# Where the norms of an encoder trunk round their tiles: the shift moved behind the rounding

## The edit

For all eight tiles ScalarE forms xh from the scaled tile with the shift as bias, as it did for the even tiles. The shift of x itself becomes a function of its own, on ScalarE for the even tiles and on VectorE for the odd ones. On both engines it comes one tile later in the program, and it waits until xh of its tile is done (it overwrites what xh is formed from). VectorE's shift of tile 7 stands behind its tile 7 with nothing in between. The `low_of_x` of an odd tile waits for `x_dve` as well. ScalarE's plain copy for the odd tiles goes away.

```
 def low_of_x(n, q, tiles):             # GpSimd
     pool.wait_ge(xh_done, KD * g + k + 1)
     if n and k in BY_ACT:
         pool.wait_ge(x_act, len(BY_ACT) * (g - SEQS) + upto(BY_ACT, k))
+    elif n:
+        pool.wait_ge(x_dve, len(BY_DVE) * (g - SEQS) + upto(BY_DVE, k))

 def tile(q, k):                        # ScalarE
-    if k in BY_ACT or not more:
-        act.wait_ge(scaled, KD * m + k + 1)
-        if more:
-            act.activation(h_k, x_k, ACT.Identity, bias=b).then_inc(xh_done, 1)
-            act.wait_ge(xh_done, KD * (m + SEQS) + k + 1)
-        act.activation(x_k, x_k, ACT.Identity, bias=b).then_inc(x_act, 1)
-    elif more:
-        act.wait_ge(x_dve, len(BY_DVE) * m + upto(BY_DVE, k))
-        act.activation(h_k, x_k, ACT.Copy).then_inc(xh_done, 1)
+    act.wait_ge(scaled, KD * m + k + 1)
+    if more:
+        act.activation(h_k, x_k, ACT.Identity, bias=b).then_inc(xh_done, 1)
+    else:
+        act.activation(x_k, x_k, ACT.Identity, bias=b).then_inc(x_act, 1)
+
+def shift(q, k):                       # ScalarE
+    m, x_k = SEQS * ln + q, x[:, k, part(q)]
+    act.wait_ge(xh_done, KD * (m + SEQS) + k + 1)
+    act.activation(x_k, x_k, ACT.Identity, bias=vc("ln_b", ln * KD + k)).then_inc(x_act, 1)

 for k in range(KD):                    # ScalarE, q = 0 (q = 1 without the lines after the shift)
     tile(0, k)
+    if more and k - 1 in BY_ACT:
+        shift(0, k - 1)
     if k == 0:
         last(1)
...
 def tile(q, k):                        # VectorE
     dve.scalar_tensor_tensor(x_k, x_k, vc("ln_g", ...), ps[:, VAR_BANK[q], part(q)], ...).then_inc(scaled, 1)
-    if k in BY_DVE and more:
-        dve.wait_ge(scaled, KD * m + k + 1)
+
+def shift(q, k):                       # VectorE
+    if more:
+        m, x_k = SEQS * ln + q, x[:, k, part(q)]
+        dve.wait_ge(xh_done, KD * (m + SEQS) + k + 1)
         dve.scalar_tensor_tensor(x_k, x_k, vc("ln_b", ln * KD + k), zero, ALU.add, ALU.add).then_inc(x_dve, 1)

     tile(0, k)                         # VectorE, q = 0
     if k == 0:
         last(1)
+    if k - 1 in BY_DVE:
+        shift(0, k - 1)
     if k == 5:
         variance(1)
+shift(0, KD - 1)
 for k in range(own_):
     sub(1, k)
...
     tile(1, k)                         # VectorE, q = 1
+    if k - 1 in BY_DVE:
+        shift(1, k - 1)
     if k == LOW_DVE[0] + 2:
         low(1, LOW_DVE[0])
+shift(1, KD - 1)
 low(1, LOW_DVE[1])
```

More of the change, by code:

```diff
@@ L2474, in low_of_x @@
                     dve.wait_ge(x_act, len(BY_ACT) * (g - SEQS) + upto(BY_ACT, k))
+                elif n:
+                    dve.wait_ge(x_dve, len(BY_DVE) * (g - SEQS) + upto(BY_DVE, k))
                 dve.tensor_tensor(xl[:, k, part(q)], x[:, k, part(q)], xh[:, k, part(q)].bitcast(F32),
```

## What the kernel has to compute

```
def layer_norm(x, g, b):
    mu = jnp.mean(x, axis=-1, keepdims=True)
    var = jnp.mean(jnp.square(x - mu), axis=-1, keepdims=True)
    return (x - mu) * lax.rsqrt(var + LN_EPS) * g + b

x = layer_norm(ALPHA * x + 0.5 * swiglu_ffn(x, ...), ln_g[l, 0], ln_b[l, 0])
x = layer_norm(ALPHA * x + mix(x), ln_g[l, 1], ln_b[l, 1])
x = layer_norm(ALPHA * x + 0.5 * swiglu_ffn(x, ...), ln_g[l, 2], ln_b[l, 2])
```

## Where the time went without the edit

| | |
|---|---|
| median of the runs | 2367.24 us (2366.89 to 2369.07) |
| profiled execution | 2367.52 us, span 2365.7 us |
| TensorE busy | 2340.5 us, 99% |
| VectorE busy | 1701.5 us, 72% |
| ScalarE busy | 1157.2 us, 49% |
| GpSimd busy | 592.3 us, 25% |
| granted TensorE clock, mean | 0.998 of full speed |

### Profiler output for the unedited kernel

One profiled execution on the slowest core, in us unless ns is written; L12 is line 12 of the kernel. 1 busy time (PEld: TensorE's weight loads), 2 busy tenths in 40 slices (PEclk: granted clock), 3 DMA queues, 4 the chain that ended last, 5 costly groups with the idle time before them and its releaser, 6 DMA issues.

```text
span 2365.7 us, 40265 instructions
## 1 busy us (share of the span) xinstructions
PE 2340.5 (99%) x15948; PEld 2055.4 (87%) x15948; DVE 1701.5 (72%) x2228; ACT 1157.2 (49%) x1664; POOL 592.3 (25%) x310
## 2 busy tenths in 40 slices
PE   9999999999999999999999999999999999999998
PEld 8989987777788989989989988888888888998997
DVE  7818768998779728769728665798987547962857
ACT  5525537985446525536525534455554334552543
POOL 2040044001241030141030144333333334013013
PEclk9999999999999999999999999999999999999999
DMA  5333232232123333223333323222222222333332
GB/s 172 101 108 101 88 114 78 80 87 72 54 88 101 95 109 108 91 88 112 94 99 108 98 98 91 81 72 81 81 81 72 80 77 85 108 94 110 110 98 73
DMA packets 64720, 220.98 MB, mean 93 GB/s; under 512 B 11066, under 2 KB 15674, under 8 KB 64414
## 3 DMA queue, kind: packets, MB, share of 16 engines
q1 hardware_dynamic: 64542, 218.47, 29.8%
HBM read 216.35 MB, written 2.10 MB: 92 GB/s over the span
## 4 chain that ended last, share of the span: by engine, by line
PE 87%; DVE 9%; ACT 1%; issue 1%; POOL 1%; DMA 0%; SPq 0%; ACTq 0%; DVEq 0%
PE ps L735 13%; PE ps L737 13%; PE ps L736 13%; PE ps L920 11%; PE ps L921 11%; PE ps L919 11%; PE ps L717 2%; PE ps L723 2%; PE ps L718 2%; DVE sb_x L2433 1%; PE ps L1374 1%; DVE sb_wl L2567 1%; DVE sb_x L2425 1%; DVE sb_x L2437 1%; PE ps L1433 1%
## 5 line engine op out<-in xcount | busy, mean ns | idle before, releaser
L621 POOL TENSOR_TENSOR sb_low<-sb_src,sb_hi 128x1408 fp32r<-128x1408 f32 x60 | 194.9, 3249 | 1086.3 <-ACT sb_hi L1551 1086.2
L621 POOL TENSOR_TENSOR sb_wl<-sb_raw,sb_wh 128x1024 fp32r<-128x1024 f32 x114 | 284.9, 2499 | 518.6 <-ACT sb_wh L1551 494.8
L2242 DVE TENSOR_TENSOR sb_low<-sb_src,sb_hi 128x1024 fp32r<-128x1024 f32 (+1 forms) x304 | 329.5, 1091 | 71.7 <-ACT sb_hi L1615 60.8
L1615 ACT ACTIVATE sb_hi<-sb_src 128x1024 fp32r<-128x1024 f32 (+1 forms) x304 | 286.1, 947 | 186.0 <-PE ps L921 100.4
L919 PE MATMUL ps<-sb_tt,sb_hi 128*128 128x256 f32 x1216 | 344.1, 283 | 0.0
L920 PE MATMUL ps<-sb_tt,sb_low 128*128 128x256 f32 x1216 | 344.1, 283 | 0.0
L921 PE MATMUL ps<-sb_tt,sb_hi 128*128 128x256 f32 x1216 | 344.1, 283 | 0.0
L1551 ACT ACTIVATE sb_wh<-sb_raw 128x1024 fp32r<-128x1024 f32 x139 | 147.0, 1058 | 253.5 <-PE ps L737 222.2
L920 PE MATMUL ps<-sb_xh,sb_low 128*128 128x256 f32 x912 | 258.1, 283 | 0.0
L921 PE MATMUL ps<-sb_xl,sb_hi 128*128 128x256 f32 x912 | 258.1, 283 | 0.0
L919 PE MATMUL ps<-sb_xh,sb_hi 128*128 128x256 f32 x912 | 258.1, 283 | 0.0
(11 more groups left out here) (419 smaller groups left out, 5116.4 us busy)
## 6 DMA issues: line engine op xcount, KB each, us to landing
sb_src<-w_s SPq DMA_DIRECT2D x76, 768.0 KB, 4.3
sb_src<-w_out SPq DMA_DIRECT2D x64, 704.0 KB, 4.1
sb_raw<-w_od SPq DMA_DIRECT2D x80, 512.0 KB, 3.6
sb_raw<-w_ev SPq DMA_DIRECT2D x40, 512.0 KB, 3.7
sb_src<-w_s SPq DMA_DIRECT2D x76, 256.0 KB, 2.9
sb_src<-w_in SPq DMA_DIRECT2D x16, 512.0 KB, 3.6
sb_raw<-w_evo SPq DMA_DIRECT2D x8, 512.0 KB, 3.6
sb_raw<-w_odo SPq DMA_DIRECT2D x8, 512.0 KB, 3.7
```

Source lines behind the costliest of these rows:

```text
L621: pool.tensor_tensor(sl.wl[:, 0:n], sl.raw[:, 0:n], sl.wh[:, 0:n].bitcast(F32), ALU.subtract).then_inc(lo_done, 1)
L1615: act.activation(hi[:, lo_:hi_at, :], groups(i)[g], ACT.Copy).then_inc(hi_s[g], 1)
L2242: dve.tensor_tensor(low[:, a_:b_, :], groups(i)[g], hi[:, a_:b_, :].bitcast(F32), ALU.subtract).then_inc(lo_s[g], 1)
```

## Forecast, written ahead of the run

TensorE was busy 99%, but in five norms the chain ran along VectorE, whose stream was taken to set the time. 4 x 1.58 + 1.45 = 7.8 us took 2367.5 to 2375.3, median 2375; range 2369 to 2380.

## On the chip

About level: a run takes 0.41% more time than it did.

The kernel after takes 2377.57 us (median of five runs, 2376.43 to 2379.88) against 2367.24 before (2366.79 to 2369.07, five runs): a ratio of 1.0041, with a 95% interval of 1.0031 to 1.0052, which is 7 to 12 us. The change makes the kernel slower, by 0.4%. The profiled executions stand at 2376.43 and 2367.52, 8.9 apart.

What follows compares the result with a forecast made beforehand.

Steps and rivals of the forecast that it cites:

- longer still: Rival: GpSimd's xl slowed by 0.3 us and GpSimd late to wake, 2.2 us for a norm, 2378 us; chance 0.07.
- Part 1: ScalarE in the norms: odd tiles' copies become Identities, 0.42 against 0.34 us, hidden by VectorE's longer pair: no cost.
- Part 2: In the norms VectorE's shifts wait for ScalarE's xh, 1.05 us from tile start; pairs take 1.45, subtractions begin 0.85 late.
- Part 3: At a norm's end ScalarE's shift 6 stands behind xh 7; GpSimd's xl 6 reaches TensorE 1.6 or 1.5 us late.
- 1.58 for a norm: The added time in us forecast for each of the norms 2, 3, 4 and 5.
- Part 4: The norms one by one: 1.58 us more for each of norms 2 to 5, 1.45 for norm 1.
- the 0.3 is no term of the sum: VectorE's xl 7 slowed by 0.3 us beside GpSimd adds nothing, as TensorE needs it only after the later xl 6.
- VectorE doesn't wait: Rival: xh is done in time, so VectorE's shifts in the norms start at once; faster, 2362 us; chance 0.09.
- xl 6 is on time: Rival: GpSimd catches up, only xh of tile 7 counts, 5 x 0.93 = 4.7 us, 2371.9 us; chance 0.12.
- hidden: Rival: some later wait of a stage absorbs the norms' delay, no change, 2367 us; chance 0.06.

Runs made afterwards that it cites:

- e5: Kernel before, with xh of the odd tiles formed by an Identity with bias instead of a Copy: 2367.83 us, ratio 1.0001.
- e3: Kernel after, with two of the second sequence's subtractions moved ahead of VectorE's shift of tile 7 of the first sequence: 2374.17 us, ratio 1.0028.
- e4: Kernel after, with VectorE's shifts of tiles 1 and 3 one tile later still: 2377.85 us, ratio 1.004.
- e7_shift6_held: Kernel after, second sequence: ScalarE's shift of tile 6 ahead of its tile 7, GpSimd held until VectorE's xl of tile 7 is done: 2374.51 us.
- e2: Kernel after, with ScalarE's shift of tile 6 of the second sequence moved ahead of its tile 7: 2381.44 us, ratio 1.0056.
- e9: Kernel before, with VectorE's xl of tile 4 of the second sequence moved behind the shift of tile 7: 2366.14 us, ratio 0.9994.
- e1: Kernel before, with only ScalarE's shift of an even tile coming one tile later: 2380.32 us, ratio 1.0049.

## Afterwards

### Why the prediction was right

The direction, the two mechanisms and, nearly, the size were right: 7.8 forecast, 8.98 in the norms and 10.3 by the medians. The median, 2377.57, lies 0.6 above the 2373 to 2377 of my forecast and inside the range. It is nearer to the 2378 of "longer still" than to my 2375, but that rival is not what happened: GpSimd's xl 6 takes 0.73 in the norms shown, as alone, and starts 0.13 after ScalarE's shift (1082.22 to 1082.35).

- **Part 1** stands: e5.
- **Part 2** stands, a little too large for q = 0. The round trip shows in the pairs of 1.45 and in the waits of 0.2 and 0.6. The subtractions are 0.73 late, not 0.85. That it reaches the end of the norm is shown by e3.
- **Part 3** stands: the chain leaves the norm through shift 6 and xl 6, and TensorE waits 0.42 for GpSimd. From tile 0 of q = 1, xl 6 starts after 727.99 - 721.27 = 6.72 (6.84 forecast) and TensorE has it after 7.50; with GpSimd's signal at 0.05 instead of the 0.14 taken for it, that is 0.2 earlier than forecast. My expectation that the idle time ahead of xh 7 would grow from 0.5 to 1.4 failed: it is 0.57, 0.32, 1.15, 0.33 and 0.32 in the five norms, since TensorE spends the delay at earlier tiles. The 1.58 for a norm is no sum of its rows either; they give 1.62 with the slow signal and 1.52 with the quick one.
- **Part 4** holds the step that failed: "the 0.3 is no term of the sum". Xl 7 is the last part that TensorE waits for, by the rows. In the second norm it ends at 729.00, and the next matmul starts at 729.28, 0.51 behind that of xl 6, where in the unbroken run of before it was two of the steps of 0.12, 0.24. These 0.27 made up for the two terms that I had too large (0.12 and 0.2), which is luck, so that the norms 2, 4 and 5 came out at 1.66, 1.54 and 1.63 against 1.58. In the first norm nothing made up for it: xl 7 ends at 376.36 where it ended at 374.65, 1.71 late and not 1.45; it starts 1.50 later and takes 0.94, not 0.73.
- **The third norm** is the other 0.8, and xl 4 is where it arises. It has 0.34 of idle time ahead of it and then takes 0.90, not 0.42, beside a GpSimd xl that began 0.13 ahead of it. So tile 7 starts 1080.80 - 1074.81 = 5.99 after tile 0, where it starts 726.43 - 721.27 = 5.16 after it in the second norm. In e4, where xl 4 takes 0.42 in this norm, 1.13 come back. GpSimd also starts its run of five late here, 1077.08 - 1074.81 = 2.27 after tile 0 and not 723.23 - 721.27 = 1.96, but that is not the cause: in the third norm of e7_shift6_held it starts after 1.95, and xl 4 has the same 0.34 and takes 0.82. Why xl 4 starts late in this norm alone stays open.

The rival that VectorE doesn't wait is refuted by the idle rows, and "xl 6 is on time" by TensorE's 0.42; "hidden" fails since the rest of the span is unchanged and the norms are not.

### What to carry to other kernels

A shift that waits for the instruction ahead on its own engine cost 0.10 us; the same shift behind another engine's result needs a round trip of 1.05, so put that much independent work in between, and for the last one of a run, where there is none, fetch some from what follows (e3). Ask of every moved instruction who waits for it: here shift 4 and shift 6 were small on ScalarE and stood ahead of xl 4 on VectorE and xl 6 on GpSimd. And an engine that is through earlier starts its next instruction earlier, which can hold another engine for longer than was gained (e2).

### What the runs showed of the hardware

GpSimd and VectorE hold each other when both read two operands from SBUF. Whichever begins first keeps its time, and the other ends after it. VectorE's xl that starts 0.07 to 0.31 after a GpSimd instruction ends 0.28 to 0.29 after that one's end: in norm 1 after (375.35 + 0.73 = 376.08, xl 7 to 376.36), in the kernel before (373.64 + 0.73 = 374.37, to 374.65), in e9 (1075.47, to 1075.75) and beside the long split in e2 (379.32, to 379.61). The other way round GpSimd's 0.73 became 1.75 behind a VectorE instruction of 1.22, and a lead of 0.06 or 0.05 us decided which of the two was held (e1). The Trainium skill (GPSIMD Engine Reference, Key points) says that GpSimd shares its SBUF interfaces with VectorE and that the two contend at instructions with two SBUF inputs; these runs agree.

In the norms of all ten profiles there is no exception. VectorE's xl begins during an xl of GpSimd 91 times and never ends less than 0.28 after it; GpSimd's begins during one of VectorE's 46 times and never ends less than 0.58 after it. One row looks like an exception, VectorE's xl 4 of 0.42 in the second norm of the kernel after, within GpSimd's run of five. It starts 0.02 before the fourth of the five ends, and it is the fifth, begun 0.16 behind it at 726.25, that takes 0.86 instead of 0.73.

TensorE's granted clock fell to 0.50 for 3.4 us behind waits of 1.44 in e1 and 1.97 in e2 (twice), and stayed at 1.00 in the first five norms of the kernel after, whose longest are 1.15 and 0.42 in one norm. Behind the first norm of e1, with 0.88 and 0.76, it fell too. The length of a wait alone doesn't decide it: in e1 the clock stayed at 1.00 behind the 1.45 of the fifth norm. Where it falls, a wait of TensorE costs more than its length: the second norm of e1 lost 0.78 more than the fifth (3.69 against 2.91), with nearly the same waits.
